# Expert tokens gathered once at compact positions, copied per expert, with the next expert's gate and up ahead of down

## The chip, the cores and the metric

The kernel runs on one core of a Trainium2 chip. The metric is the time of one execution on the device in microseconds (us). Before the change it is 1259.6 us, the median of three runs (1256.33 to 1261.21). Engines are named as in the profile: PE (TensorE; PEld is its weight load), DVE (VectorE), ACT (ScalarE), POOL (GpSimd) and SP (SyncE, which here only issues DMAs).

## What is computed

One inference step of two layers over 384 tokens (128 context and 256 latent ones) of 1024 channels. Layer 0 is an attention and Hyena mixer, layer 1 a recurrent block. Behind each stands a mixture of 16 experts, which is where the change lies. Of the reference:

```python
N_EXPERTS = 16; TOP_K = 2; D_EXPERT = 512; D_MODEL = 1024
def moe(h, router_w, router_b, w_gate, w_up, w_down):
    scores = jax.nn.sigmoid((h @ router_w).astype(jnp.float32))
    ...  # best of 4 groups of experts, then the two best experts in it: idx, w
    gates = jnp.sum(jax.nn.one_hot(idx, N_EXPERTS, dtype=jnp.float32) * w[..., None], axis=-2)
    hid = jnp.einsum('bld,edf->blef', h, w_gate)
    up = jnp.einsum('bld,edf->blef', h, w_up)
    act = jax.nn.silu(hid) * up * gates[..., None].astype(h.dtype)
    return jnp.einsum('blef,efd->bld', act, w_down)
...
x = x + g2 * moe(h, router_w, router_b, moe_w_gate[l], moe_w_up[l], moe_w_down[l])
```

Each token goes to two experts, so 768 rows are spread over 16 experts, 48 on average. Everything is float32; TensorE runs such a matmul as two records in the profile (a transpose is one record).

## The kernel before, in words

Every engine has its own program, written by hand, in order, with semaphores between engines. No planner moves anything; an engine that waits holds up all that stands behind it in its program.

**Weights.** An expert has 2048 KB each of gate, up and down weights. SBUF holds two experts (buffers `wg`, `wu`, `wd`, each for b = 0 and 1, expert e in b = e % 2). SP loads them in `experts(l)` (L300 to L313): for each expert in turn it waits until gate has last read its buffer (`g_used`), issues the gate load, waits for `gu_used` and issues the up load, waits for `dn_used` and issues the down load. `dn_used[b]` is raised by ACT in `y_out` (L1126), when the down matmuls of an expert have ended. The loads of experts 0 and 1 are issued before the routing is known; the first of the others waits for expert 0.

**Routing.** DVE computes the two experts of each token. A few small matmuls give each token's position within its expert (`posm`) and each expert's number of tokens (`counts`), L1447 to L1456; `pos_ready` then releases all engines. If an expert has more than 128 tokens (2 x CAP), a dense branch runs (not touched, apart from where the largest count is kept). Otherwise each expert is worked in one half of 64 slots (CAP), or, if it has more than 64 tokens, in two halves.

**One expert on PE** (`body`, L749 to L761), for each half:
1. gate and up (L709): 32 matmuls, 64 token columns as weights, 256 weight columns moving, from the gathered and transposed tokens `hTg`.
2. the gather of the next expert (L679): 6 matmuls, a 0/1 matrix `place` (token by slot) as weights and the tokens `h` moving in pieces of 512 columns. It leaves rows (slots by channels) in PSUM. DVE makes `place` for one expert in `places` (L1501, three instructions).
3. two transposes of the expert's activation (L724), which ACT (silu, L1105) and DVE (product with up, L1512) have made from PSUM.
4. four transposes of the next expert's gathered rows (L692), after ACT has copied them to SBUF (L1071). ACT then copies the transposed tokens into `hTg` (L1086).
5. down (L741): 8 matmuls of 512 columns, once ACT has copied the transposed activation (L1115). ACT copies the result out (`y_out`, L1136), and POOL stores it to DRAM (L443, L447).

After the last expert POOL gathers each token's two rows from DRAM, and DVE sums them with their gates.

## Time and profile before

| | |
|---|---|
| median of the runs | 1259.6 us |
| the profiled execution's own time | 1257.61 us |
| its span, first to last instruction | 1255.7 us |
| PE busy | 1097.1 us (87%) |
| DVE, ACT, POOL busy | 344.1, 262.3, 117.9 us |
| mean granted TensorE clock, as a share of full speed | 0.946 |
| bytes moved by DMA | 321.56 MB, 256 GB/s over the span |
| gate, up and down loads | 32 each of 2048 KB |

The two expert stages take somewhat over two fifths of the span: each runs from its first gate and up matmul (at 431.91 us in layer 0, at 949.02 us in layer 1) to its last down. Busy time says little by itself: it averages over stages with different limits. The timelines and the windows of one stage show what ends last there, and the DMA queue's rows when a load was issued and how long it took to land.

### The profile page before, as it was taken

How to read it: one execution, taken by the hardware profiler on the slowest of the kernel's cores; microseconds unless marked ns; L12 is line 12 of the kernel's file. 1: busy time of each engine (PE TensorE's matmuls, PEld its weight loads, DVE VectorE, ACT ScalarE, POOL GpSimd, SP SyncE). 2: the span in 40 equal slices, each digit the busy share in tenths (PEclk: the TensorE clock that was granted, in tenths of full speed). 3: DMA queues.
4: the chain of work that ended last, by engine and by line, in shares of the span. 5: the costliest groups of instructions: out<-in, count | busy, mean ns of one | idle time of the engine just before them, and what ended most of it. 6: DMA issues, size and time to landing. Idle time of an engine off the chain costs nothing.

```text
span 1255.7 us, 15427 instructions
## 1 busy us (share of the span) xinstructions
PE 1097.1 (87%) x5766; PEld 563.0 (45%) x5767; DVE 344.1 (27%) x741; ACT 262.3 (21%) x494; POOL 117.9 (9%) x188
## 2 busy tenths in 40 slices
PE   4898999888998899999999659997889999999980
PEld 1233555435456344544444235553354445544440
DVE  3622310555646300000000064575530000000004
ACT  1130100100501021111111051890101111111112
POOL 5012410011000000000000230000000000000002
PEclk9899999988997899999999879998969999999995
DMA  8789491347646479999999552211286999779964
GB/s 309 261 301 277 191 297 67 117 168 270 238 165 247 177 291 354 390 328 413 413 400 363 191 207 69 68 65 67 77 326 221 408 413 413 255 256 352 413 246 159
DMA packets 118412, 321.56 MB, mean 256 GB/s; under 512 B 8680, under 2 KB 9769, under 8 KB 111642
## 3 DMA queue, kind: packets, MB, share of 16 engines
q1 hardware_dynamic: 105584, 286.32, 60.7%
q0 software_dynamic: 10016, 32.64, 7.8%
q10 hardware_dynamic: 2762, 1.92, 0.5%
q8 instruction: 33, 0.54, 0.2%
q14 instruction: 17, 0.14, 0.0%
HBM read 304.50 MB, written 16.36 MB: 256 GB/s over the span
## 4 chain that ended last, share of the span: by engine, by line
PE 72%; DMA 8%; DVE 8%; ACT 6%; issue 3%; DVEq 2%; SPq 0%; ACTq 0%; POOL 0%; POOLq 0%
PE ps L709 21%; PE ps L477 20%; PE ps L741 11%; PE ps L679 8%; PE ps L608 7%; DMA mods<-in_ada_w 2%; PE ps L692 2%; DMA W<-in_a_in_w 2%; ACT mods L1071 2%; PE ps L507 2%; DMA W<-in_ada_w 1%; DMA mods<-in_hy_d 1%; PE ps L494 1%; DMA W<-y_rows,row_i 1%; DVE h L1356 1%
## 5 line engine op out<-in xcount | busy, mean ns | idle before, releaser
L709 PE MATMUL ps<-W,mods 128*64 128x256 f32 x2432 | 268.0, 379 | 2.3 <-ACT mods L1086 2.3
L709 PEld LDWEIGHTS ps<-W,mods 128*64 128x64 f32 x2432 | 174.6, 137 | 103.0 <-issue 19.9
L477 PE MATMUL ps<-hT,W 128*128 128x384 f32 (+1 forms) x596 | 201.0, 497 | 5.9 <-ACT hT L1035 3.4
L1512 DVE TENSOR_TENSOR mods<-mods,ps 128x256 f32<-128x256 f32 x38 | 15.5, 420 | 522.3 <-ACT mods L1105 522.3
L477 PEld LDWEIGHTS ps<-hT,W 128*128 128x128 f32 x596 | 113.7, 192 | 93.6 <-issue 12.2
L741 PE MATMUL ps<-W,mods 128*64 128x512 f32 x608 | 139.2, 604 | 1.7 <-issue 1.7
L679 PE MATMUL ps<-h,E 128*64 128x512 f32 x456 | 107.4, 612 | 6.4 <-issue 6.4
L608 PE MATMUL ps<-W,hT 128*128 128x512 f32 x192 | 86.0, 605 | 10.3 <-DVE hT L1724 9.2
L447 POOL DMA_DIRECT2D y_rows<-mods x52 | 27.3, 525 | 596.4 <-ACT mods L1136 594.2
L741 PEld LDWEIGHTS ps<-W,mods 128*64 128x64 f32 x608 | 41.2, 138 | 77.0 <-issue 77.0
L608 PEld LDWEIGHTS ps<-W,hT 128*128 128x128 f32 x192 | 36.5, 194 | 58.1 <-issue 56.6
L679 PEld LDWEIGHTS ps<-h,E 128*64 128x64 f32 x456 | 33.4, 141 | 62.0 <-issue 57.7
L1071 ACT ACTIVATE mods<-ps 128x512 f32<-128x512 f32 x38 | 22.0, 596 | 112.7 <-PE ps L679 112.7
L477 PE MATMUL ps<-h,W 128*128 128x512 f32 (+2 forms) x120 | 38.6, 484 | 7.6 <-DVE h L1316 6.1
L1105 ACT ACTIVATE mods<-ps 128x256 f32<-128x256 f32 x32 | 12.2, 382 | 149.7 <-PE ps L709 149.7
L568 PE MATMUL ps<-const 128*128 128x512 f32 x70 | 39.3, 718 | 2.8 <-ACT mods L1136 1.2
L692 PE MATMUL ps<-const,mods 128*128 128x128 f32 x152 | 23.6, 284 | 19.6 <-ACT mods L1071 19.6
L477 PE MATMUL ps<-W 64*128 64x128 f32 (+5 forms) x180 | 34.7, 387 | 4.0 <-DVE W L1587 4.0
L1136 ACT ACTIVATE mods<-ps 128x512 f32<-128x512 f32 x32 | 19.1, 596 | 88.1 <-PE ps L741 88.1
L507 PE MATMUL ps<-mods,scT 128*2 128x512 f32 x192 | 26.3, 629 | 9.2 <-DMA mods<-in_ada_w 9.2
L477 PEld LDWEIGHTS ps<-W 64*128 64x128 f32 (+2 forms) x180 | 24.7, 200 | 21.1 <-issue 10.6
L592 PE MATMUL ps<-const,h 128*128 128x128 f32 x72 | 12.5, 339 | 22.9 <-DVE h L1347 19.9
(257 smaller groups left out, 939.5 us busy)
## 6 DMA issues: line engine op xcount, KB each, us to landing
W<-in_moe_w_gate SPq DMA_DIRECT2D x32, 2048.0 KB, 12.5
W<-in_moe_w_up SPq DMA_DIRECT2D x32, 2048.0 KB, 15.0
W<-in_moe_w_down SPq DMA_DIRECT2D x32, 2048.0 KB, 12.2
mods<-in_ada_w SPq DMA_DIRECT2D x30, 1024.0 KB, 5.0
W<-in_ada_w SPq DMA_DIRECT2D x18, 1024.0 KB, 8.7
W<-in_a_in_w SPq DMA_DIRECT2D x6, 2048.0 KB, 14.5
mods<-mod_rows POOLq DMA_DIRECT2D x4, 2048.0 KB, 13.1
W<-in_c_in_w SPq DMA_DIRECT2D x4, 2048.0 KB, 9.1
```

The source lines that it names most:

```text
L447: pool.dma_start(dst[0, a, :, 0:1, :], y_h[64 * a:64 * a + 64, b, 0:1]).then_inc(q[f"y_st{b}"], 16)
L477: last = nc.tensor.matmul(out, a, b, start=(i == 0), stop=(i == len(pairs) - 1))
L507: last = nc.tensor.matmul(ps[32 * j:32 * j + 2, 7 - b % 2, :], lhs, ada_w1[p % 2][:, j * 512:(j + 1) * 512], start=(k == 0), stop=(k == KD ...
L568: nc.tensor.matmul(ps[:, bank, :], ident, const[:, 0:512], start=True, stop=True)
L608: m_ = nc.tensor.matmul(ps[:, t, :], catT[:, k, c * P:(c + 1) * P], wout[:, k, half * 512:(half + 1) * 512], start=first and k == ks[0], s ...
L679: last = nc.tensor.matmul(ps[64 * dh:64 * dh + 64, B_G[r], :], place[:, b, c, r * CAP:(r + 1) * CAP], h[:, c, 512 * dh:512 * dh + 512], st ...
L692: last = nc.tensor.transpose(ps[:, B_G[r], P * j:P * j + P], rows_g[:, r, P * j:P * j + P], ident)
L709: last = nc.tensor.matmul(ps[64 * fh:64 * fh + 64, B_GU[r], col:col + 256], hTg[:, r, 2 * (k % 4) + k // 4, :], w[:, k, 256 * fh:256 * fh ...
L741: last = nc.tensor.matmul(ps[64 * dh:64 * dh + 64, B_DN[r], :], actT_h[:, r, k % 2, 64 * (k // 2):64 * (k // 2) + 64], wd[b][:, k, 512 * d ...
L1071: return A(rows_g[:, r, :], ps[:, B_G[r], :], ACT.Copy)
L1136: A(y_h[:, b, 0, :], ps[:, B_DN[0], :], ACT.Copy).then_inc(q["y_ev"], 1)
L1512: return V.tensor_tensor(act_h[:, r, :], silu_h[:, r, :], ps[:, B_GU[r], 256:512], ALU.mult)
```

## The change

The gather is done once for all experts. The tokens of all 16 experts get compact positions, expert after expert (the position in the expert plus the sum of the counts before it, `off_a`): 768 slots. A gather unit `u` handles 256 slots and half of the channels: it takes pieces of `h` (128 tokens by 128 channels) as weights and the 0/1 matrix `place` (128 tokens by 256 slots) as the moving operand, so the tokens arrive in PSUM already transposed, and ACT copies them to `hTc`. Six units make a layer: two ahead of the first gate and up, one behind it, three within the first experts. DVE makes `place` for 256 slots (`places(j)`, two passes, one for each of a token's two experts). For each expert DVE then copies its 64 or 128 columns from `hTc`, at an offset read from `counts`, into one of two buffers `hTg` (`staged`); expert 0 reads `hTc` itself. The transposes of gathered rows and both ACT copies per expert are gone. `body` on PE is written in another order, and ACT and DVE follow it. SP's and POOL's programs are as before (POOL reads the largest count elsewhere).

The core of the diff (buffers, counters and the start values of semaphores left out):

```diff
-                    def gather(e, b, n):
-                        pe.wait_ge(q["p_ready"], e + 1)
-                        pe.wait_ge(q["g_ev"], e + 1)
...
+                    def gather(u):
+                        pe.wait_ge(q["p_ready"], u // 2 + 1)
+                        pe.wait_ge(q["pc_ev"], (1, 1, 2, 4, 5, 6)[u])
+                        for k in range(4):
+                            bank, col = 2 * (u == 1) + k // 2, 2 * P * (k % 2)
                             for c in range(TC):
+                                last = nc.tensor.matmul(ps[:, bank, col:col + 2 * P], h[:, c, P * (4 * (u % 2) + k):P * (4 * (u % 2) + k) + P],
+                                                        place[:, u // 2 % 2, c, :], start=(c == 0), stop=(c == TC - 1))
+                        last.then_inc(q["pc_mm"], 1)
...
-                        pe.wait_ge(q["g_ev"], e + 2)
+                        if isinstance(e, int) and e == 0:
+                            pe.wait_ge(q["pc_ev"], 3)
+                        else:
+                            pe.wait_ge(q["st_ready"], e)
                         pe.wait_ge(q["act_ready"], e + 1)
...
-                    def body(i, last=False):
+                    def body(i, gathers=(), last=False):
                         n = [count(i * 2), count(i * 2 + 1)]
                         for b in range(2):
                             e = i * 2 + b
-                            more = not (last and b == 1)
-                            n_next = n[1] if b == 0 else count(e + 1) if more else None
-                            gate_up(i, b, n[b])
-                            if more:
-                                gather(e + 1, 1 - b, n_next)
                             act_transposes(e, n[b])
-                            if more:
-                                gather_transposes(e + 1, n_next)
+                            if not (last and b == 1):
+                                gate_up(i + b, 1 - b, count(e + 1))
+                            if b < len(gathers):
+                                gather(gathers[b])
                             down(i, b, n[b])
-                    n_first = count(0)
-                    gather(0, 0, n_first)
-                    gather_transposes(0, n_first)
-                    with pe.Fori(0, NBODY - 1) as i:
+                    gather(0)
+                    gather(1)
+                    gate_up(0, 0, count(0))
+                    gather(2)
+                    body(0, gathers=(3, 4))
+                    body(1, gathers=(5,))
+                    with pe.Fori(2, NBODY - 1) as i:
                         body(i)
```

On ACT, `rows` and the old `gathered` go; the new `gathered(u)` is one copy of 1024 columns, and `body` is `transposed_act(e)`, `silu(e + 1)`, `gathered`, `y_out(e)`. On DVE:

```diff
+                V.tensor_tensor_scan(inc_a, ones[:, 0:NE], cnt_a, 0.0, ALU.mult, ALU.add)
...
+                V.tensor_tensor(off_a, inc_a, cnt_a, ALU.subtract)
...
+                    def places(j):
+                        if j > 1:
+                            v.wait_ge(q["pc_mm"], 2 * j - 2)
                         for c in range(TC):
+                            V.tensor_scalar(place[:, j % 2, c, :], slot2, slot_j[j][:, 0, c:c + 1], None, ALU.is_equal)
+                        v.drain()
+                        for c in range(TC):
+                            last = V.scalar_tensor_tensor(place[:, j % 2, c, :], slot2, slot_j[j][:, 1, c:c + 1],
+                                                          place[:, j % 2, c, :], ALU.is_equal, ALU.add)
                         last.then_inc(q["p_ready"], 1)
+                    def staged(e, b):
...
+                            if not isinstance(e, int) or e >= 3:
+                                v.wait_ge(q["gu_mm"], e)
+                        def half(r):
+                            o = v.value_load(counts[0:1, bass.ds(e + NE, 1)], min_val=0, max_val=2 * T - CAP * r)
+                            return V.tensor_copy(hTg[b][:, r], hTc[:, :, :, bass.ds(o + CAP * r, CAP)])
...
                             if not (last and b == 1):
-                                places(e + 1, 1 - b)
-                            act_(e)
+                                act_(e + 1)
+                            if not last:
+                                staged(e + 2, b)
```

Three places of the engines' orders. In a branch pair the first row of matmuls is the second half (more than 64 tokens), the other the first half. On PE, in the loop over experts of layer 0, before (L709 gate and up, L679 gather, L724 transposes of the activation, L692 of the gathered rows; down, L741, follows):

```order
L709 MATMUL ps<-W,mods 64x256 x32
L682 COMPARE_AND_BRANCH
L679 MATMUL ps<-h,E 64x512 x6
L682 UNCONDITIONAL_BRANCH
L679 MATMUL ps<-h,E 64x512 x6
L727 COMPARE_AND_BRANCH
L724 MATMUL ps<-const,mods 128x128 x2
L727 UNCONDITIONAL_BRANCH
L724 MATMUL ps<-const,mods 128x128 x2
L694 COMPARE_AND_BRANCH
L692 MATMUL ps<-const,mods 128x128 x4
L694 UNCONDITIONAL_BRANCH
```

And after, in the changed file's line numbers (L719 transposes of the activation, L704 gate and up, L736 down):

```order
L722 COMPARE_AND_BRANCH
L719 MATMUL ps<-const,mods 128x128 x2
L722 UNCONDITIONAL_BRANCH
L719 MATMUL ps<-const,mods 128x128 x2
L676 TENSOR_LOAD counts
L709 COMPARE_AND_BRANCH
L704 MATMUL ps<-W,hT 64x256 x32
L709 UNCONDITIONAL_BRANCH
L704 MATMUL ps<-W,hT 64x256 x32
L740 COMPARE_AND_BRANCH
L736 MATMUL ps<-W,mods 64x512 x8
L740 UNCONDITIONAL_BRANCH
```

The gather and its transposes have left the loop, and the gate and up of the next expert now stand between the transposes and the down of this one.

On PE, ahead of the loop in layer 0, before (gather and transposes of expert 0, then the loop):

```order
L669 TENSOR_LOAD counts
L682 COMPARE_AND_BRANCH
L679 MATMUL ps<-h,E 64x512 x6
L682 UNCONDITIONAL_BRANCH
L679 MATMUL ps<-h,E 64x512 x6
L694 COMPARE_AND_BRANCH
L692 MATMUL ps<-const,mods 128x128 x4
L694 UNCONDITIONAL_BRANCH
L692 MATMUL ps<-const,mods 128x128 x4
L766 UNCONDITIONAL_BRANCH
```

And after (L685 is the gather):

```order
L685 MATMUL ps<-E,h 128x256 x24
L676 TENSOR_LOAD counts
L709 COMPARE_AND_BRANCH
L704 MATMUL ps<-W,mods 64x256 x32
L709 UNCONDITIONAL_BRANCH
L704 MATMUL ps<-W,mods 64x256 x32
L685 MATMUL ps<-E,h 128x256 x12
```

Two units of 12 matmuls now stand ahead of the first gate and up, and a third behind it.

On DVE, behind the branch in layer 0, before (L1501 makes the first expert's matrix):

```order
L1466 UNCONDITIONAL_BRANCH
L1501 TENSOR_SCALAR E<-const,E 128x128 x3
L1528 TENSOR_SCALAR E<-const 128x48
L1530 TENSOR_TENSOR E<-E 128x48
L1533 TENSOR_TENSOR E<-E 128x48
```

And after (L1483 and L1486 are the two passes of `places`, for units 0 and 1, then for 2 and 3):

```order
L1447 UNCONDITIONAL_BRANCH
L1529 COPY E<-const 128x128
L1530 TENSOR_SCALAR E<-const 128x128
L1531 MEMSET mods 128x2x4x64
L1532 TENSOR_TENSOR E<-E 128x48
L1534 TENSOR_TENSOR E<-E 128x96
L1536 TENSOR_REDUCE E<-E 128x6
L1539 TENSOR_SCALAR E<-E 128x6 x2
L1483 TENSOR_SCALAR E<-E 128x256 x3
L1486 SCALAR_TENSOR_TENSOR E<-E 128x256 x3
L1483 TENSOR_SCALAR E<-E 128x256 x3
L1486 SCALAR_TENSOR_TENSOR E<-E 128x256 x3
```

The first gather now waits for eight more rows of DVE's work than before.

## Rows read from the trace of the kernel before

**Rows 1.** Chain that ended last, the page's part 4, shares of the span by engine:

```profile
PE 72%; DMA 8%; DVE 8%; ACT 6%; issue 3%; DVEq 2%; SPq 0%; ACTq 0%; POOL 0%; POOLq 0%
```

**Rows 2.** Groups of instructions by line: busy us, mean ns, idle before and its releaser:

```profile
L709 PE MATMUL ps<-W,mods 128*64 128x256 f32 x2432 | 268.0, 379 | 2.3 <-ACT mods L1086 2.3
...
L679 PE MATMUL ps<-h,E 128*64 128x512 f32 x456 | 107.4, 612 | 6.4 <-issue 6.4
...
L692 PE MATMUL ps<-const,mods 128*128 128x128 f32 x152 | 23.6, 284 | 19.6 <-ACT mods L1071 19.6
...
L608 PE MATMUL ps<-W,hT 128*128 128x512 f32 x192 | 86.0, 605 | 10.3 <-DVE hT L1724 9.2 <-DVE W L1613 0.7 <-DVE hT L1634 0.4
...
L1011 ACT ACTIVATE h<-x 128x1024 f32<-128x1024 f32 x12 | 12.6, 1052 | 59.3 <-DVE x L1387 56.6 <-DVE x L1464 2.8
...
L1365 DVE COPY hT<-ps 128x512 f32<-128x512 f32 x6 | 3.9, 686 | 9.4 <-PE ps L592 9.4
```

**Rows 3.** Timeline of TensorE, ordinary expert: start us, us, instructions, idle before:

```profile
576.65 7.08 PE L709 MATMUL ps<-W,mods 128*64 128x256 f32 x64
583.56 2.74 PE L679 MATMUL ps<-h,E 128*64 128x512 f32 x12
...
587.83 3.65 PE L741 MATMUL ps<-W,mods 128*64 128x512 f32 x16
591.32 7.08 PE L709 MATMUL ps<-W,mods 128*64 128x256 f32 x64
```

**Rows 4.** Timeline of TensorE, the ends of both stages and a second half:

```profile
431.91 7.13 PE L709 MATMUL ps<-W,mods 128*64 128x256 f32 x64 [1.23 <-ACT mods L1086]
...
449.98 13.98 PE L709 MATMUL ps<-W,mods 128*64 128x256 f32 x128
...
701.57 0.44 PE L724 MATMUL ps<-const,mods 128*128 128x128 f32 x2 [1.49 <-DVE mods L1512]
...
702.79 5.28 PE L741 MATMUL ps<-W,mods 128*64 128x512 f32 x16 [0.78 <-issue]
...
949.02 7.13 PE L709 MATMUL ps<-W,mods 128*64 128x256 f32 x64 [1.09 <-ACT mods L1086]
...
1220.00 3.65 PE L741 MATMUL ps<-W,mods 128*64 128x512 f32 x16 [0.90 <-issue]
```

**Rows 5.** Windows: us, busy of PE, PEld, DVE, ACT, POOL, clock, DMA share, GB/s:

```profile
575.00:590.00 15.00, 14.43 (x102) 7.23 (x100) 1.01 (x4) 2.51 (x5) 1.04 (x2) 1.00 1.04 413
```

**Rows 6.** Timeline of SyncE's queue: two up loads issued:

```profile
583.82 2.03 SPq L311 DMA_DIRECT2D W<-in_moe_w_up  x1
...
598.48 3.06 SPq L311 DMA_DIRECT2D W<-in_moe_w_up  x1
```

**Rows 7.** DMA issues at 583.82, 598.48 and 386.66: KB, us to landing:

```profile
W<-in_moe_w_up SPq DMA_DIRECT2D x1, 2048.0 KB, 16.0
...
W<-in_moe_w_up SPq DMA_DIRECT2D x1, 2048.0 KB, 17.2
...
W<-in_moe_w_gate SPq DMA_DIRECT2D x1, 2048.0 KB, 8.5
```

**Rows 8.** Waits of SyncE's queue: us in total, times, longest:

```profile
SPq L313 <- ACTq L1126: 209.2, 28, 14.1
```

**Rows 9.** Timeline of VectorE and TensorE at the first gather of layer 0:

```profile
419.67 0.68 DVE L1501 TENSOR_SCALAR E<-const,E 128x128 f32<-128x128 f32 x3 [0.93 <-issue]
...
423.68 5.39 PE L679 MATMUL ps<-h,E 128*64 128x512 f32 x12 [3.04 <-issue]
```

**Rows 10.** Windows, columns as above: granted clock behind TensorE's pauses:

```profile
700.10:702.75 2.65, 0.44 (x2) 0.20 (x2) 0.42 (x1) 0.77 (x2) 0.00 (x0) 0.99 0.08 32
...
702.80:706.10 3.30, 3.30 (x8) 1.00 (x10) 0.00 (x0) 0.00 (x0) 0.00 (x0) 0.50 0.00 0
...
423.70:429.10 5.40, 5.37 (x12) 1.22 (x12) 0.29 (x2) 0.00 (x0) 0.00 (x0) 0.50 0.00 2
```

More of the change, by code:

```diff
@@ new lines, in build @@
+        y_h = hT_t[:, 0:2048].rearrange("p (b r n) -> p b r n", b=2, r=2)
+        place = E[:, 1024:2560].rearrange("p (b c n) -> p b c n", b=2, c=TC)
+        slot2 = E[:, 2704:2704 + 2 * P]
+        hots = E[:, 192:384].rearrange("p (a z) -> p a z", a=2)[:, :, 0:48].rearrange("p a (c e) -> p a c e", c=TC)
+        slot_t = E[:, 704:800].rearrange("p (a c e) -> p a c e", a=2, c=TC)
+        slot_j = [E[:, 800 + 8 * i:806 + 8 * i].rearrange("p (a c) -> p a c", a=2) for i in range(3)]
+        cnt_a, inc_a, off_a = (E[:, 832 + 16 * i:848 + 16 * i] for i in range(3))
@@ L234, in build @@
-        cnt_f = E[0:1, 2608:2608 + NE + 1]
+        counts = ctx.enter_context(nc.sbuf_tensor("counts", [1, 2 * NE + 1], mybir.dt.int32))
+        cnt_f = E[0:1, 2608:2608 + 2 * NE + 1]
         y_d = nc.dram_tensor("y_rows", (NE * 2 * CAP, D), FP, kind="Internal").ap()
@@ L432, in moe_pool @@
                 pool.wait_ge(s["pos_ready"], l + 1)
-                with pool.If(pool.value_load(counts[0:1, NE:NE + 1]) <= 2 * CAP):
+                with pool.If(pool.value_load(counts[0:1, 2 * NE:2 * NE + 1]) <= 2 * CAP):
                     with pool.Fori(0, NBODY) as i:
@@ L620, in moe @@
                     mm(ps[:, c, 0:NE], [(ones, R["t1"][:, a, :]) for a in range(c)] + [(tri, R["t1"][:, c, :])])
-                mm(ps[0:1, 3, 0:NE], [(ones[:, 0:1], R["t1"][:, a, :]) for a in range(TC)]).then_inc(s["pos_mm"], 1)
+                mm(ps[:, 3, 0:NE], [(ones, R["t1"][:, a, :]) for a in range(TC)]).then_inc(s["pos_mm"], 1)
                 keep_clock(3, 7)
                 pe.wait_ge(s["pos_ready"], l + 1)
-                with pe.If(pe.value_load(counts[0:1, NE:NE + 1]) > 2 * CAP):
+                with pe.If(pe.value_load(counts[0:1, 2 * NE:2 * NE + 1]) > 2 * CAP):
                     with pe.Fori(0, NBODY) as i:
@@ L1043, in moe @@
                 act.wait_ge(s["pos_ready"], l + 1)
-                with act.If(act.value_load(counts[0:1, NE:NE + 1]) > 2 * CAP):
+                with act.If(act.value_load(counts[0:1, 2 * NE:2 * NE + 1]) > 2 * CAP):
                     with act.Fori(0, NBODY) as i:
@@ L1136, in y_out, with body @@
                         A(y_h[:, b, 0, :], ps[:, B_DN[0], :], ACT.Copy).then_inc(q["y_ev"], 1)
-                    def body(i, first=False, last=False):
+                    def body(i, gathers=(), first=False, last=False):
                         for b in range(2):
                             e = i * 2 + b
-                            silu(e, b)
-                            if not (last and b == 1):
-                                rows(e + 1)
                             transposed_act(e)
                             if not (last and b == 1):
-                                gathered(e + 1)
+                                silu(e + 1, 1 - b)
+                            if b < len(gathers):
+                                gathered(gathers[b])
                             y_out(i, b, first)
-                    rows(0)
                     gathered(0)
-                    body(0, first=True)
-                    with act.Fori(1, NBODY - 1) as i:
+                    gathered(1)
+                    silu(0, 0)
+                    gathered(2)
+                    body(0, gathers=(3, 4), first=True)
+                    body(1, gathers=(5,))
+                    with act.Fori(2, NBODY - 1) as i:
                         body(i)
@@ L1159, in _ @@
                 act.sem_inc(q["de_actT"], 2)
-                act.sem_inc(q["g_ev"], 1)
+                act.sem_inc(q["pc_ev"], 1)
                 act.sem_inc(q["tr_ev"], 1)
@@ L1464, in gated_sum @@
                     V.tensor_tensor(x[:, c, :], x[:, c, :], total[:, c, :], ALU.add).then_inc(s["moe_x"], 1)
-                with v.If(v.value_load(counts[0:1, NE:NE + 1]) > 2 * CAP):
+                with v.If(v.value_load(counts[0:1, 2 * NE:2 * NE + 1]) > 2 * CAP):
                     V.memset(acc, 0.0)
@@ L1540, in moe @@
                     v.drain()
-                    with v.Fori(0, NBODY - 1) as i:
+                    staged(1, 1)
+                    places(2)
+                    act_(0)
+                    body(0)
+                    body(1)
+                    with v.Fori(2, NBODY - 1) as i:
                         body(i)
```

102 lines of the change are left out of this document (44 added, 58 removed).

## The prediction, made before the changed kernel ran

> **What bounds the kernel now.** I read the chain that ended last first: 72% of the span is TensorE [rows 1]. Then the timeline of an ordinary expert (one of at most 64 tokens) in the expert stage [rows 3]: gate and up (L709) start at 576.65, the gather at 583.56, down (L741) at 587.83, the next gate and up at 591.32. So gate and up take 6.9 us, down takes 3.5, a period 14.7, and TensorE is the engine that never waits long. The reader should then look at what runs beside it. The windows view gives 413 GB/s and a DMA share of 1.04 in that stretch [rows 5]: the queues are full. SyncE issues the up loads of two neighbouring experts at 583.82 and 598.48 [rows 6], and they land 16.0 and 17.2 us later [rows 7], at 599.8 and 615.7. That is **15.9 us per expert for the loads against 14.7 for TensorE**. The loads fall behind with every ordinary expert and catch up only at experts with a second half, whose gate and up alone take 14.0 (449.98 in [rows 4]). The timeline has six such runs of 128 records: experts 1, 5 and 12 of layer 0, 7, 8 and 9 of layer 1. Since none holds over 128 tokens, the changed branch is the one that runs. A stage lasts from 431.91 to 702.79 + 5.28, 276.2 us, in layer 0, and from 949.02 to 1220.00 + 3.65, 274.6 us, in layer 1 [rows 4].
>
> **What goes and what comes on TensorE.** The gathers and their transposes go: 107.4 + 23.6 us busy over both layers [rows 2]. In comes, for each layer, six gathers of 12 matmuls, each two records of 256 columns on 128 weights. L608 is the nearest row: 192 records of 512 columns in 86.0 us, 0.448 each, so 0.224 for 256 columns. A gather is 24 x 0.224 = 5.4 us, six are 32 a layer, 65 in all. TensorE loses 66 us of work, and the short waits for ScalarE's two copies per expert too. An ordinary expert would then need 6.9 + 3.5 + 0.5 = 10.9 us. That is far under 15.9, so what is late next is the load of the weights, and the question is when loads are issued.
>
> **What the new order does to the loads.** SyncE's program is unchanged and in order: gate, up, down load of one expert after the other, each waiting for its buffer. Its longest wait is already that of the down load, 209.2 us [rows 8]. Before, down of e stood ahead of gate and up of e+1. Now it stands behind. So the down load of e+2 is issued only when down of e ends, after gate and up of e+1, and the gate and up loads of e+3, whose buffers are by then free, stand behind it in SyncE's queue and leave with it. Loads now leave as a burst of three, once per expert, at the end of down. A burst needs 15.9 us; the first load into an empty queue lands after 8.5 [rows 7], where 2.1 MB at 413 GB/s are 5.1, so an empty queue costs 3.4. After a burst lands, TensorE does gate and up, then down, and only then issues the burst after the one now under way: 6.9 + 3.5 + 0.7 for start and issue = 11.1 us. The queue stays full if that is under 15.9 - 3.4 = 12.5; above it the queue is empty for the difference.
>
> **The start.** Ahead of the first gather VectorE now has three more small steps before the branch and eight small ones, a fill and twelve 256-wide ones (six for each half of slots) behind it, of which the first six must end. Three 128-wide ones take 0.68 [rows 9], 512 wide takes 0.69 [rows 2]; I estimate 0.23 for a small one, 0.37 for 256. 11 x 0.23 + 0.5 + 6 x 0.37 = 5.2 where 0.68 stood: the matrix is ready at about 425 instead of 420.4. The gather starts near 425 instead of 423.68 (where TensorE was late by itself). Two gathers at full clock are 10.8; the first 4 us run at half clock, as the one of before did ([rows 10], 0.50), which costs 2; a ScalarE copy of 1024 columns costs 1.05 [rows 2] and 0.6 of start. First gate and up: 425 + 10.8 + 2 + 1.6 = 439.4, **7.5 us later**. Bounds 5 (no half clock) and 12 (half clock throughout). I take it for both layers.
>
> **The sum for a layer**, from the first gate and up. Until the first down ends: 6.9, a gather 5.4, 0.5, gate and up of expert 1 (13.9 in layer 0, 6.9 in layer 1), a gather 5.4, 3.5: 35.6 and 28.6. Only the gate and up loads of expert 2 went ahead; now the first full burst leaves: 8.5 + 5.1 + 5.1 = 18.7. Twelve more at 15.9: 190.8 (the last down load alone lands meanwhile). Then the last gate and up 7.3, down of expert 14 3.5, transposes 0.44, 0.78 (702.79, [rows 4]), last down 3.5: 15.5. Together 260.6 and 253.6; with the start 268.1 and 261.1, against 276.2 and 274.6: **-8.1 and -13.5**, if the queue never empties. It does:
> Layer 0: the second burst leaves 20.0 after the first (0.8, 6.9, a gather 5.4, the second half's down 6.9), empty for 20.0 + 3.4 - 18.7 = 4.7; the third comes 0.6 late; gate and up of experts 5 and 12 make 11.1 into 18.0, 5.5 each. 16.3.
> Layer 1: 1.2 and 2.8 at the gathers; the three in a row 5.5, 5.0, 5.0. 19.5.
> At full clock that is +8.2 and +6.0, or +14.
>
> **The clock.** An ordinary expert now waits 15.9 - 11.1 = 4.8 us for its weights. In the trace TensorE idled 1.49 and 0.78 around the last transposes of layer 0, and the down behind it ran at 0.50, the 1.2 GHz level, for 5.28 instead of 3.65 [rows 4, 10]. So each wait costs about 1.6 us of the work behind it. 11.1 + 1.6 = 12.7 is 0.2 over the limit of 12.5; a spell twice as long would be 1.8 over. Some nine experts a layer wait so. Bounds: 0 and 9 x 1.8 = 16 per layer. I take 0.3 x 9 + 1.6 for the last expert = 4 per layer, nearest to the one row. +8.
> The Trainium skill, TensorE: Matmul & The Clock Gate, section "HAM oscillation — how this bites in real kernels", says that matmul bursts parted by DMA waits each begin at the lower clock. That speaks against this change: by it the sum is 1280, and if a wait of 4.8 us left the clock alone it would be 1272. The trace agrees in its one case, with 0.50.
> DMA: Bandwidth & Descriptors of the Trainium skill, section "Anatomy of one DMA — SWDGE (gpsimd) path", has about 2 us as the fixed cost of a transfer on another engine's path; by it the gaps above would be some 12 us smaller in sum, 1268. Here the first load of the stage shows 3.4 [rows 7], so the row is used.
>
> **What is hidden.** The copy of an expert's columns into its buffer (VectorE, L1365's 0.69 for 512 columns, twice with a second half) follows silu and the product, about 1.4 after gate and up; with its loads of counts and offset it ends some 3 us after, while down and transposes take 3.9. Cover gone, it would add under 1 us where TensorE does not wait for loads anyway. ScalarE loses two 0.60 copies per half. POOL's stores are as before.
>
> **Total.** Profiled execution of before: 1257.6 (span 1255.7), 2.0 under the median of the three runs. 1257.6 + 14 + 8 = **1280 us**, slower by 1.7%.
>
> **Rivals.**
> A, faster: the queue never empties. One mechanism: the burst's 3.4 us vanish because bursts overlap. Then -8.1 - 13.5 = -22: 1236. It decides where TensorE's 11.1 (12.7 with the clock) stays under 15.9 less the true fixed cost; for it, loads under way show no fixed cost in [rows 7]; against it, second halves exceed any such limit (18.0). Chance 0.08.
> B, faster still: the loads are no limit and TensorE alone counts: 16 transposes, 19 halves of 10.4 and four gathers after the first gate and up are 229, with 7.5 of start 236 against 276 and 275: 1179. Against it: 413 GB/s [rows 5] would have to be passed. Chance 0.02.
> C, no change: half of the gaps, little of the clock: 1257.6 + 4 = 1262. Chance 0.12.
> D, worse: two spells of low clock for each waiting expert, or copies late at the second halves: +14 + 2 x 14 = 1300. Chance 0.13.
> My forecast: 0.65.
>
> **Range and chances.** Low end: gaps smaller by 1.4 each (nine of them, 12), clock at no cost (8): 1260, I take 1262, since both at once are unlikely. High end: half of D and a start of 10: 1298. What can be told from no change is about 0.5%, 6.3 us. Slower by more: forecast and D, 0.78. Within: C, 0.12. Faster: A and B, 0.10.
>
> **What would show it.** Right: first gate and up near 439 and 956; the three loads issued together at each end of down; TensorE's largest idle time before gate and up ended by the DMA of W, 3 to 5 us per ordinary expert; an expert period near 16; stretches of clock 0.50 in the stage; the DMA share about 1 but with holes at second halves. Wrong: gate and up waiting for VectorE's copy, a period under 15, or a clock of 1.00 throughout.

## The result and the profile after

The changed kernel takes **1294.7 us** (median of 4 runs, 1291.4 to 1298.4), the kernel before 1259.7 (1256.3 to 1261.2): a ratio of 1.028, 95% interval 1.025 to 1.032. The forecast was slower, 1280, range 1262 to 1298. The profiled execution, the slowest of the four, took 1298.4 with a span of 1296.6, so its span is 40.9 us longer than that of before. The rows below say where these lie.

The chain that ended last, the page's part 4, answers to [rows 1]:

```profile
PE 55%; DMA 26%; DVE 9%; ACT 4%; issue 3%; DVEq 2%; SPq 1%; POOL 0%; ACTq 0%; POOLq 0%
```

TensorE's share fell from 72% to 55%, and that of transfers rose from 8% to 26%. The groups by line (busy us, mean ns of one, idle just before and its releaser) answer to [rows 2]; L704 is gate and up (L709 before), L736 down, L685 the new gather:

```profile
L704 PE MATMUL ps<-W,hT 128*64 128x256 f32 x1280 | 160.9, 416 | 51.8 <-DMA W<-in_moe_w_up 51.8
...
L704 PE MATMUL ps<-W,mods 128*64 128x256 f32 x1152 | 143.3, 413 | 33.9 <-DMA W<-in_moe_w_up 30.6
...
L685 PE MATMUL ps<-E,h 128*128 128x256 f32 x288 | 66.3, 389 | 4.3 <-DVE E L1486 4.3
```

Two things are to be seen. Gate and up waited 2.3 us in all before, and now 82.4 for the up load (51.8 + 30.6). And the same 2432 records, which were busy for 268.0 us, are now busy for 160.9 + 143.3 = 304.2: they run at a lower clock (granted 0.87 in the middle of the stage, in the windows below).

TensorE's timeline of layer 0, in the middle of the stage, answers to [rows 3] (start us, us, instructions, idle before and its releaser):

```profile
572.45 9.97 PE L704 MATMUL ps<-W,hT 128*64 128x256 f32 x64 [5.66 <-DMA W<-in_moe_w_up]
582.25 3.60 PE L736 MATMUL ps<-W,mods 128*64 128x512 f32 x16
...
589.14 8.47 PE L704 MATMUL ps<-W,mods 128*64 128x256 f32 x64 [2.92 <-DMA W<-in_moe_w_up]
...
606.36 10.08 PE L704 MATMUL ps<-W,hT 128*64 128x256 f32 x64 [4.95 <-DMA W<-in_moe_w_up]
...
622.41 8.81 PE L704 MATMUL ps<-W,mods 128*64 128x256 f32 x64 [2.17 <-DMA W<-in_moe_w_up]
```

A period was 14.7 us. Now it is (622.41 - 572.45) / 3 = 16.7, each of these gate and ups begins behind a wait of 2 to 6 us for its weights, and its row shows 8.5 to 10.1 us in place of 7.1 (6.9 from its start to the next one's).

SyncE's queue in the same stretch answers to [rows 6], the landings of the first three of these loads (KB, us from issue) to [rows 7]:

```profile
551.98 0.37 SPq L320 DMA_DIRECT2D W<-in_moe_w_down  x1
552.55 0.37 SPq L316 DMA_DIRECT2D W<-in_moe_w_gate  x1
553.01 5.14 SPq L318 DMA_DIRECT2D W<-in_moe_w_up  x1
...
566.50 0.37 SPq L320 DMA_DIRECT2D W<-in_moe_w_down  x1
```

```profile
W<-in_moe_w_down SPq DMA_DIRECT2D x1, 2048.0 KB, 10.0
...
W<-in_moe_w_gate SPq DMA_DIRECT2D x1, 2048.0 KB, 14.5
...
W<-in_moe_w_up SPq DMA_DIRECT2D x1, 2048.0 KB, 19.1
```

The three loads leave within 1.0 us, at the end of a down (other bursts of the layer take up to 1.6), and land at 562.0, 567.1 and 572.1. The wait that holds them is SyncE's for the down buffer, against 209.2 in [rows 8]:

```profile
SPq L320 <- ACTq L1100: 351.8, 28, 28.1
```

Two windows show what that does to the bytes that the queues move (us, busy of PE, PEld, DVE, ACT, POOL, granted clock, DMA share, GB/s):

```profile
444.00:474.00 30.00, 30.00 (x214) 20.64 (x212) 1.60 (x4) 4.65 (x7) 0.00 (x0) 1.00 0.38 141
...
560.00:640.00 80.00, 59.54 (x362) 29.46 (x360) 4.24 (x10) 7.11 (x16) 5.40 (x10) 0.87 1.02 392
```

and the same two in the kernel before:

```profile
444.00:474.00 30.00, 28.72 (x204) 15.08 (x204) 1.34 (x5) 5.54 (x12) 1.09 (x2) 1.00 0.77 284
...
560.00:640.00 80.00, 76.79 (x532) 38.49 (x528) 5.33 (x20) 14.06 (x28) 5.24 (x10) 1.00 1.04 413
```

At the start of the stage (first window) the queues carry half of what they did; in the middle (second) 392 GB/s where they carried 413, and the granted clock is 0.87 where it was 1.00. The starts and the ends of the two stages answer to [rows 4]:

```profile
439.13 7.13 PE L704 MATMUL ps<-W,mods 128*64 128x256 f32 x64 [1.56 <-issue]
...
725.45 3.65 PE L736 MATMUL ps<-W,mods 128*64 128x512 f32 x16 [1.38 <-ACT mods L1089]
...
978.06 7.13 PE L704 MATMUL ps<-W,mods 128*64 128x256 f32 x64 [1.57 <-issue]
...
1260.94 3.65 PE L736 MATMUL ps<-W,mods 128*64 128x512 f32 x16 [1.27 <-ACT mods L1089]
```

From these the 40.9 us split without a remainder. Layer 0 starts 439.13 - 431.91 = 7.2 later and its stage takes 290.0 instead of 276.2, +13.8. Layer 1 starts 8.0 later beyond layer 0's 21.0, and takes 286.5 instead of 274.6, +11.9. So **15 us are the later starts and 26 the longer stages**.

### The profile page after: what moved, and what is told of

Same layout as the page of the kernel before. It is cut to its first block, busy times and chain, and to the rows that moved or that the text cites. A ratio compares the mean times of both kernels' runs of the same rounds, so it can differ in the third digit from the quotient of the medians.

```text
span 1296.6 us, 14606 instructions
## 1 busy us (share of the span) xinstructions
PE 1076.8 (83%) x5446; PEld 595.7 (46%) x5447; DVE 356.4 (27%) x741; ACT 231.0 (18%) x430; POOL 117.7 (9%) x188
## 4 chain that ended last, share of the span: by engine, by line
PE 55%; DMA 26%; DVE 9%; ACT 4%; issue 3%; DVEq 2%; SPq 1%; POOL 0%; ACTq 0%; POOLq 0%
PE ps L484 18%; DMA W<-in_moe_w_up 18%; PE ps L704 15%; PE ps L615 7%; PE ps L736 6%; PE ps L685 4%; DMA mods<-in_ada_w 4%; DMA W<-in_a_in_w 2%; PE ps L514 1%; DMA mods<-in_hy_d 1%; PE ps L501 1%; DMA W<-y_rows,row_i 1%; PE ps L599 1%; DVE h L1332 1%; DVE W L1443 1%
## 5 line engine op out<-in xcount | busy, mean ns | idle before, releaser
L704 PE MATMUL ps<-W,hT 128*64 128x256 f32 x1280 | 160.9, 416 | 51.8 <-DMA W<-in_moe_w_up 51.8
L484 PE MATMUL ps<-hT,W 128*128 128x384 f32 (+1 forms) x596 | 198.2, 491 | 5.7 <-ACT hT L1029 3.0
L704 PE MATMUL ps<-W,mods 128*64 128x256 f32 x1152 | 143.3, 413 | 33.9 <-DMA W<-in_moe_w_up 30.6
L704 PEld LDWEIGHTS ps<-W,hT 128*64 128x64 f32 x1280 | 104.4, 151 | 104.4 <-issue 70.0
L736 PE MATMUL ps<-W,mods 128*64 128x512 f32 x608 | 136.4, 593 | 2.7 <-ACT mods L1089 2.7
L704 PEld LDWEIGHTS ps<-W,mods 128*64 128x64 f32 x1152 | 89.4, 149 | 84.5 <-issue 50.8
L454 POOL DMA_DIRECT2D y_rows<-hT x52 | 27.3, 525 | 686.4 <-ACT hT L1110 684.2
L736 PEld LDWEIGHTS ps<-W,mods 128*64 128x64 f32 x608 | 43.8, 137 | 76.3 <-issue 73.0
L685 PE MATMUL ps<-E,h 128*128 128x256 f32 x288 | 66.3, 389 | 4.3 <-DVE E L1486 4.3
L685 PEld LDWEIGHTS ps<-E,h 128*128 128x128 f32 x288 | 55.0, 194 | 16.7 <-DVE E L1486 6.3
L484 PEld LDWEIGHTS ps<-W 64*128 64x128 f32 (+2 forms) x180 | 25.9, 207 | 21.5 <-issue 11.2
L1110 ACT ACTIVATE hT<-ps 128x512 f32<-128x512 f32 x32 | 19.1, 596 | 80.5 <-PE ps L736 80.5
```

The costliest lines, as they stand in the source:

```text
L454: pool.dma_start(dst[0, a, :, 0:1, :], y_h[64 * a:64 * a + 64, b, 0:1]).then_inc(q[f"y_st{b}"], 16)
L484: last = nc.tensor.matmul(out, a, b, start=(i == 0), stop=(i == len(pairs) - 1))
L685: last = nc.tensor.matmul(ps[:, bank, col:col + 2 * P], h[:, c, P * (4 * (u % 2) + k):P * (4 * (u % 2) + k) + P], place[:, u // 2 % 2, c, ...
L704: last = nc.tensor.matmul(ps[64 * fh:64 * fh + 64, B_GU[r], col:col + 256], tok[:, k // 4, k % 4, :], w[:, k, 256 * fh:256 * fh + 256], st ...
L736: last = nc.tensor.matmul(ps[64 * dh:64 * dh + 64, B_DN[r], :], actT_h[:, r, k % 2, 64 * (k // 2):64 * (k // 2) + 64], wd[b][:, k, 512 * d ...
L1110: A(y_h[:, b, 0, :], ps[:, B_DN[0], :], ACT.Copy).then_inc(q["y_ev"], 1)
```

## Experiments

The theory: down of e now frees its buffer behind gate and up of e+1, while SyncE still asks for that buffer first, so loads leave late and in bursts, and the queue runs empty. The rivals: the lower clock is what costs; or the loads were at their limit in any order.

### 1. The loads in TensorE's new order

```diff
-    for each e:  wait g_used, load gate e; wait gu_used, load up e; wait dn_used, load down e
+    load_gu(0, 0)                        # wait g_used, load gate; wait gu_used, load up
+    with sp.Fori(0, NBODY - 1) as i:
+        load_gu(i, 1); load_dn(i, 0)     # load_dn: wait dn_used, load down
+        load_gu(i + 1, 0); load_dn(i, 1)
+    load_gu(NBODY - 1, 1); load_dn(NBODY - 1, 0); load_dn(NBODY - 1, 1)
```

> The changed kernel (1294.7 us) with one edit, in SyncE's program: the loads are issued in the order gate e+1, up e+1, down e, which is the order in which TensorE now uses and frees the buffers. Work on TensorE, VectorE and ScalarE is untouched. Theory (the burst: the wait for the down buffer, which now is freed last, holds back the gate and up loads behind it, and the time lost is that of an empty load queue): gate and up loads leave at the end of gate and up, the queue does not run empty, and the gate and up of experts 2 to 15 follow at 15.9 us or faster where weights lie ready. From the first gate load of a layer (443 in layer 0) 14 experts x 15.9 + 3.4 puts the last weights at 670 and the last down of layer 0 at about 681 to 690 instead of 729.1: 40 to 48 us less per layer, in all 1200 to 1220. Rival 1 (the clock: TensorE falls to its lower clock at each wait, and that, not the queue, is what costs): the waits of some 5 us per expert are still there, so gate and up stay at 8.5 to 10.1 us, and the time stays within 10 us of 1294.7. Rival 2 (the engine was only ever waiting for bytes: 413 GB/s is the limit): the loads were already at the limit and the order of them changes nothing, 1294.7.

Measured: **1225.2** (1223.9 to 1225.6; before 1258.9; ratio 0.973, 0.970 to 0.976). That is 69 us less than the changed kernel, and faster than the kernel before. The start and end of layer 0's stage, and the middle, from TensorE's timeline (gate and up are L715 here, down L747):

```profile
437.87 7.13 PE L715 MATMUL ps<-W,mods 128*64 128x256 f32 x64 [1.56 <-issue]
...
564.53 7.13 PE L715 MATMUL ps<-W,mods 128*64 128x256 f32 x64
...
579.86 9.69 PE L715 MATMUL ps<-W,hT 128*64 128x256 f32 x64 [4.40 <-DMA W<-in_moe_w_up]
...
595.89 8.51 PE L715 MATMUL ps<-W,mods 128*64 128x256 f32 x64 [2.54 <-DMA W<-in_moe_w_up]
611.55 8.81 PE L715 MATMUL ps<-W,hT 128*64 128x256 f32 x64 [3.35 <-DMA W<-in_moe_w_up]
...
688.06 3.65 PE L747 MATMUL ps<-W,mods 128*64 128x512 f32 x16 [1.39 <-ACT mods L1100]
```

The stage takes 253.8 us instead of 290.0. Until 575 no gate and up waits for weights. From then on the period is (611.55 - 579.86) / 2 = 15.8, that of the loads. The windows of this run:

```profile
444.00:474.00 30.00, 30.00 (x208) 20.21 (x204) 1.60 (x4) 4.84 (x8) 0.00 (x0) 1.00 0.92 343
...
560.00:640.00 80.00, 66.32 (x446) 35.40 (x444) 4.67 (x11) 6.68 (x15) 5.26 (x10) 0.87 1.04 413
```

In the first, the queues carry 343 GB/s where the changed kernel has 141. The second is the more telling: the clock is 0.87 as in the changed kernel, gate and up take 8.5 to 9.7, and yet the queues carry 413 GB/s without a hole. So in this stretch, where loads do not wait for TensorE, the lower clock alone costs nothing. Rival 1 expected within 10 us of 1294.7 and rival 2 no change: both fall as whole explanations. The theory expected a little too much: the end of layer 0, 691.7, lies just behind the 681 to 690 expected, the layer gains 37.4 us instead of 40 to 48, and the time lies 5 us above the 1200 to 1220. The edit changes two things at once: gate and up loads leave by the end of gate and up and not of down, so at least a down (3.6 us) earlier, and they land ahead of the down load, not behind it. How the 69 us divide between the two is not shown.

### 2. The new gathering in the old order

```diff
-    act_transposes(e); gate_up(e + 1); gather(...); down(e)
+    gate_up(e); gather(...); act_transposes(e); down(e)
```

ScalarE's and VectorE's steps follow in the same order.

> One part of the change alone: the new gathering by compact positions and the copies per expert stay, but TensorE, ScalarE and VectorE work through an expert in the old order (gate and up of e, transposes of e, down of e), so that down of e again stands ahead of gate and up of e+1. SyncE's program is as in both kernels. Theory (the order is what costs, the gathering is what saves): gate and up loads of e+2 leave at the end of gate and up of e, and the queue stays full, but TensorE now waits at each expert for silu, product and copy, some 2.3 us, so that an ordinary expert takes 6.9 + 1.5 + 0.4 + 0.8 + 3.5 = 13.1 us, under the 15.9 of its loads, and one with a second half about 25. The stage of layer 0 then ends near 690 to 705 instead of 729.1: 1225 to 1250 in all. Rival (the copies per expert or the later start are what costs, not the order): the time stays above 1275.

Measured: **1266.4** (1262.5 to 1268.0; ratio 1.006, 1.004 to 1.007). That is neither the theory's 1225 to 1250 nor the rival's 1275 and more. The order is worth 28 us, but the gathering by itself gains nothing. From TensorE's timeline:

```profile
440.39 7.13 PE L704 MATMUL ps<-W,mods 128*64 128x256 f32 x64 [1.59 <-issue]
...
589.46 7.08 PE L704 MATMUL ps<-W,mods 128*64 128x256 f32 x64
...
598.05 0.44 PE L719 MATMUL ps<-const,mods 128*128 128x128 f32 x2 [1.51 <-DVE mods L1514]
599.26 3.65 PE L736 MATMUL ps<-W,mods 128*64 128x512 f32 x16 [0.78 <-issue]
602.75 7.08 PE L704 MATMUL ps<-W,hT 128*64 128x256 f32 x64
```

An ordinary expert takes 13.3 us as worked out (13.1), under the loads' 15.9, and gate and up hardly wait. But the stage starts 8.5 us later than before, and the last down of layer 0 begins at 708.47 and ends at 712.1, 4 us behind the 708.1 of before ([rows 4], 702.79 + 5.28). The expectation left out a term: behind the first gate and up stand four more gathers of 5.45, 21.8 us, and TensorE has no waits there that could absorb them. 440.4 + 13 x 13.3 + 3 x 25 = 688.3, and with the gathers 710.1, where 712.1 was found.

### 3. The clock held by dummy matmuls

```diff
     act_transposes(e, n[b])
+    if not gathers:
+        with pe.If(n[b] <= CAP):
+            keep_clock(4, 7)      # four 128x512 matmuls into unused bank 7
     gate_up(i + b, 1 - b, count(e + 1))
```

> The changed kernel with one edit on TensorE: ahead of gate and up of the next expert, from the third expert of a layer on and only behind ordinary experts, four matmuls of 128x512 into an unused bank, 3.6 us at full clock, in a wait that lasts some 5 us. The loads and their order are untouched. Theory (my sum: gaps in the queue cost 14 over the kernel before at full clock, the clock the rest): gate and up go from 8.5 to 10.1 back to 6.9 us, the period from 16.8 to about 15.9, and the time is near 1272. If the gaps alone cost more than I worked out, gate and up fall to 6.9 and the time lies between 1272 and 1295, the difference to 1272 being the gaps' error. Rival (the clock costs nothing because TensorE waits for weights anyway): 1295, or some us more where a dummy ends after the weights have landed.

Measured: **1284.3** (1283.1 to 1285.4; ratio 1.020, 1.017 to 1.023): 10 us less than the changed kernel, 12 more than the theory's 1272. The edit leaves out the experts whose bodies hold gathers, so the first dummies stand ahead of the sixth expert's gate and up (at 527.86 in layer 0) and not from the third expert on. The middle of layer 0:

```profile
585.58 7.13 PE L704 MATMUL ps<-W,mods 128*64 128x256 f32 x64 [2.27 <-DMA W<-in_moe_w_up]
...
601.23 7.13 PE L704 MATMUL ps<-W,hT 128*64 128x256 f32 x64 [1.29 <-DMA W<-in_moe_w_up]
...
617.35 7.13 PE L704 MATMUL ps<-W,mods 128*64 128x256 f32 x64 [1.75 <-DMA W<-in_moe_w_up]
```

and its window, columns as above:

```profile
560.00:640.00 80.00, 71.63 (x452) 36.27 (x450) 3.39 (x8) 6.83 (x15) 5.40 (x10) 1.00 1.04 413
```

With the clock at 1.00, gate and up take 7.1, the period is 15.9, and the 392 GB/s become 413. So in this order the lower clock does cost: it delays the next burst. By the medians it accounts for some 10 of the 35 us. It may be more: the dummies take some time of their own, which this run does not separate, and not every gate and up got its clock back (514.70, ahead of the first dummies, 9.52 us; 702.77, the last, 8.81).

### 4. Smaller down loads

```diff
-    sp.dma_start(wd[b], wd_d[e])
+    sp.dma_start(wd[b][:, 0:cut, :], wd_d[e][:, 0:cut, :])   # cut = 1 of 4 from the third expert on
```

> The changed kernel with the down load of experts 2 to 15 of each layer cut to a quarter of the matrix (the other three quarters are what lay in the buffer: part of the computation is left out). An expert's loads fall from 15.9 to about 12 us, the order and the moments of issue are untouched. Theory (bytes and their late issue bound an ordinary expert): a burst takes 8.5 + 5.1 - 1.5 = about 12, TensorE's 11.1 between landing and the next burst is above 12 - 3.4, so the queue still runs empty, for 2.5 us or more per expert, and the period is 11.1 + 3.4 = 14.5 or so instead of 16.8: some 50 to 60 us less, 1235 to 1245. Rival (the wait comes from TensorE's low clock, or from VectorE's copies): less than 20 us less.

Measured: **1255.0** (1241.3 to 1256.4): 40 us less than the changed kernel, between the theory's 50 to 60 and the rival's 20, so outside both. Gate and up of the eighth to the thirteenth expert started at 561.39, 576.88, 589.38, 605.60, 619.09 and 635.01: 14.7 us apart on average, near the 14.5 expected, but in turns of 12.5 to 13.5 and 15.5 to 16.2. Fewer bytes shorten the period, by 2.0 us, which the rival does not explain; that their late issue sets the rest is not separated here, and why two neighbours differ was not tested.

### 5. The new order alone, with the old gathers

```diff
+    gate_up(0) ahead of the loop
-    gate_up(e); gather(e + 1); act_transposes(e); gather_transposes(e + 1); down(e)
+    gather(e + 1); act_transposes(e); gather_transposes(e + 1); gate_up(e + 1); down(e)
```

> The kernel before (1259) with the other part of the change alone: its own gathers and transposes stay, but gate and up of e+1 stand ahead of down of e on TensorE, and ScalarE's silu of e+1 ahead of its copy of down of e. SyncE's program is as in both kernels. Theory (an order in which the down buffer is freed last, while SyncE asks for it first, costs time whatever the gathering): loads leave in bursts at the end of down; TensorE does its gather, 2.7, two sets of transposes, 1.1, and waits for two copies, some 1.6, behind the burst and not ahead of it, so an ordinary expert takes 6.9 + 3.5 + 5.4 = 15.8 us instead of 14.7, the clock stays at full speed, and gaps in the queue come behind second halves only: 15 to 20 us more per layer, 1285 to 1300. Rival (the order costs only because the new gathering leaves TensorE waiting at a lower clock): within 8 us of 1259.

Measured: **1301.9** (1299.1 to 1306.6; before 1260.7; ratio 1.034, 1.030 to 1.039). The order costs without the new gathering as well, 2 us more than the theory's 1285 to 1300. One period of TensorE, where L1087 is ScalarE's copy of the gathered columns:

```profile
584.31 7.13 PE L709 MATMUL ps<-W,mods 128*64 128x256 f32 x64 [1.03 <-ACT mods L1087]
591.27 3.60 PE L741 MATMUL ps<-W,mods 128*64 128x512 f32 x16
594.70 2.74 PE L679 MATMUL ps<-h,E 128*64 128x512 f32 x12
...
599.98 7.13 PE L709 MATMUL ps<-W,mods 128*64 128x256 f32 x64 [0.94 <-ACT mods L1087]
```

The period is 15.7 (15.8 worked out). The cause here is another one: down no longer covers ScalarE's copy, and TensorE waits for that copy 29.1 us in sum, for the up load only 3.9. From the groups by line (gate and up):

```profile
L709 PE MATMUL ps<-W,mods 128*64 128x256 f32 x2432 | 276.3, 387 | 35.2 <-ACT mods L1087 29.1
```

From 560 to 640 the granted clock is 1.00.

### 6. More work between landing and burst

```diff
     gate_up(i + b, 1 - b, count(e + 1))
+    if not gathers:
+        keep_clock(4, 7)          # 3.6 us ahead of down
     down(i, b, n[b])
```

> The changed kernel with four dummy matmuls of 128x512 into an unused bank (3.6 us at full clock) between gate and up of e+1 and down of e, from the fifth expert of a layer on. The load order is untouched; only the time between a landing and the next burst grows. Theory (the limit: once TensorE's work between landing and burst is over 12.5 us, each further us is a us of empty queue): 6.9 + 3.6 + 3.5 + 0.7 = 14.7, 2.2 over the limit, a period of about 18.2 instead of 16.7 for some eight waiting experts a layer, and 3.6 more for each of the four experts a layer around second halves: about 26 a layer, 1340 to 1350. Rival (the wait of some 5 us ahead of gate and up swallows the 3.6): the period of ordinary experts stays at 16.7 and only the second halves pay, 8 x 3.6 = 29: 1324 or less.

Measured: **1343.1** (1341.8 to 1344.3), inside the theory's 1340 to 1350 and far above the rival's 1324. TensorE's gate and up:

```profile
591.64 10.10 PE L704 MATMUL ps<-W,mods 128*64 128x256 f32 x64 [4.51 <-DMA W<-in_moe_w_up]
...
609.25 7.13 PE L704 MATMUL ps<-W,hT 128*64 128x256 f32 x64
...
628.80 8.60 PE L704 MATMUL ps<-W,mods 128*64 128x256 f32 x64 [4.85 <-DMA W<-in_moe_w_up]
...
644.91 7.13 PE L704 MATMUL ps<-W,hT 128*64 128x256 f32 x64
```

From 572.42 to 664.35 five periods average 18.4 us (18.2 expected) instead of 16.7. So of the 3.6 us some 1.9 disappear into the waits, about as the theory had it with its limit, and 1.7 do not, although TensorE still waits 4.5 to 4.9 us ahead of every other gate and up. That is the shape of a chain: landing, TensorE's work, burst, landing.

### 7 and 8. The load order again, and an earlier start

Run 7 is experiment 1 once more; run 8 adds this:

```diff
+    V.tensor_copy(slot2[:, 0:P], slot_row)                               # both ahead of the wait for pos_mm
+    V.tensor_scalar(slot2[:, P:2 * P], slot_row, float(P), None, ALU.add)
     v.wait_ge(s["pos_mm"], l + 1)
     ...
     places(0); places(1)
+    V.memset(hTc[:, :, :, 2 * T:SLOTS], 0.0)
```

> The kernel with the loads in the order gate e+1, up e+1, down e once more, beside the next one on the same chip: 1225 as found before, within 4.

> The same as the run before it, and ahead of the first gather VectorE has 1.0 us less to do: the doubled row of slots is built before the wait for the positions, where VectorE idles for 3.68 us, and the zeros behind the last slot are written after the first two gathers' matrices. Theory (VectorE's steps are what puts the first gather off): the first gather of a layer starts 0.9 us earlier, first gate and up too, and a layer whose first seven experts wait for TensorE alone ends as much earlier: 2 us in all, 1223; up to 5 if TensorE keeps its clock through the two first gathers, which take 12.3 and not 10.9 us. Rival: loads bind the end of the stage anyway, no difference.

Measured: 1226.0 (1225.2 to 1226.9; ratio 0.973, 0.970 to 0.976), and **1219.3** (1217.1 to 1228.6; ratio 0.970, 0.965 to 0.975). The first gather and the first gate and up of layer 0 in run 8:

```profile
422.96 10.60 PE L696 MATMUL ps<-E,h 128*128 128x256 f32 x48 [0.71 <-DVE E L1499]
435.12 7.13 PE L715 MATMUL ps<-W,mods 128*64 128x256 f32 x64 [1.56 <-issue]
```

In run 1 first gate and up were at 437.87, with a gather of 12.31 us, in run 7 at 438.46. So it starts 2.8 to 3.3 earlier, but little of that is the edit's. From VectorE's first step behind the positions to the first gather, the part that the edit shortens, it takes 5.9 us (417.08 to 422.96) where runs 1 and 7 take 6.6, so 0.7 less, near the 0.9 expected. The rest came otherwise: the positions were there 2.6 us sooner than in run 7, and run 1's gather took 1.7 longer. The medians are 6.7 apart, one of run 8's four times lies above all of run 7's and the intervals overlap: that this edit gains more than the 0.7 us seen here is not shown. Both beat the kernel before.

### 9. The new order alone with its loads in order

> The kernel with the new order alone (old gathers; 1301.9 measured) and with SyncE's loads in the order gate e+1, up e+1, down e, the edit that took 69 us off the changed kernel. Theory 1 (with the old gathers TensorE itself needs 15.75 us per ordinary expert in this order, as its timeline showed, and loads are late only at second halves): little comes back, 1285 to 1302, and the gain of the load order hangs on the new gathering. Theory 2 (the late bursts are the whole cost of the order): back to the kernel before, 1255 to 1265.

The edit is that of experiment 1, on the kernel of experiment 5. Measured: **1298.1** (1293.1 to 1303.9; ratio 1.031, 1.027 to 1.035), against 1301.9 (1299.1 to 1306.6). The runs overlap, so no gain is shown, as theory 1 had it. An edit that is worth 69 us with the new gathers is worth 4 or nothing with the old ones, since there TensorE's 15.7 us stand in the way. In this run gate and up wait for no weights any more, and for ScalarE's copy as long as in experiment 5:

```profile
L720 PE MATMUL ps<-W,mods 128*64 128x256 f32 x2432 | 279.7, 391 | 34.4 <-ACT mods L1098 30.1
```

Put together (us; the empty cells were not run):

| gathering | order on TensorE | loads gate, up, down of e | loads gate, up of e+1, down of e |
|---|---|---|---|
| old | old | 1259 | |
| new | old | 1266 | |
| old | new | 1302 | 1298 |
| new | new | 1295 (the change) | 1225 |

## Why the prediction came out as it did

**The bound.** TensorE at 14.7 and the loads at 15.9 per expert: this fits. With the change the loads' late issue sets the time; in experiment 1, where loads are on time, an expert takes 10.9 us while weights lie ready (553.67 to 564.53; 10.9 worked out) and 15.8 when the loads bind.

**TensorE's work.** Six gathers of 5.4 us a layer, 65 in all: 66.3 measured.

**The burst.** Right in its shape: three loads within 1.0 to 1.6 us at each end of down, and SyncE's wait for the down buffer up from 209.2 to 351.8 us. Experiments 1 and 6 show that it is the cause. Its **price was too low**. I took 3.4 for an empty queue, from one gate load that landed after 8.5 [rows 7]. Three bursts of layer 0 met an empty queue, at 474.87, 551.98 and 674.90, and their first loads took 8.9, 10.0 and 9.1, which makes 3.8 to 4.9. The limit on TensorE's work is then 11.0 to 12.1 instead of 12.5: its 11.1 at full clock stand at it, and some 12.6 or 14.0 behind a spell of lower clock above it. The kernel before could have told: a burst begins with a down load, and the down loads that met an empty queue there (450.24, 475.24 and 547.59) took 8.9 to 9.9, the gate loads (386.66, 435.80, 460.69, 533.04) 8.2 to 8.5.

DMA: Bandwidth & Descriptors of the Trainium skill, section "Anatomy of one DMA — SWDGE (gpsimd) path", has about 2 us of fixed cost for a transfer on another engine's path. The loads of this case, on SyncE's queue, show 3.8 to 4.9 instead.

**The start.** First gate and up at 439.13 (439.4 predicted), and 8.0 us later in layer 1 (7.5 taken): near, and in layer 0 by luck, since two errors cancel.

```profile
417.04 3.28 PE L484 MATMUL ps<-E,const 128*128 128x16 f32 x18 [1.46 <-DVE gates L1415]
...
426.94 10.63 PE L685 MATMUL ps<-E,h 128*128 128x256 f32 x48 [1.74 <-DVE E L1486]
```

The first gather began at 426.94, 1.9 behind the 425 of my sum: VectorE's steps took 0.5 less than I had, but began 2.5 later than before (420.36 against 417.90), 0.9 from earlier work and 1.6 since the small matmuls for the positions took 3.28 us, at a granted clock of 0.62, where they took 1.72 at 1.00. Then the two gathers took 10.63 at a clock of 1.00, without the 2 us that I had added for 4 us at half clock. No row shows those 4 us: in [rows 10] the gather ran at 0.50 throughout, 5.4 us, and the two first gathers of layer 1 took 12.07 at 0.88. The absolute 956 named for layer 1 missed: it was 978.06, since I had put down the start's shift alone, without the 12 that my own sum gave for layer 0, and layer 1 began behind a layer 0 that had grown by 21.0.

**The sum of a stage.** From the first gate and up to the last down I had 260.6 + 16.3 + 4 = 280.9 in layer 0 and 253.6 + 19.5 + 4 = 277.1 in layer 1. Measured: 290.0 and 286.5, **9.1 and 9.4 more**. Together that is the whole distance of the profiled run from my forecast, 1298.4 to 1280; the median lies 14.7 above it. In layer 0 it divides so: until the first down ends, 474.8 against 474.7, none. From there to gate and up of the fourth expert (496.31) 21.5 instead of 18.7, so 2.8: of this burst the first load took 8.9 instead of 8.5, and the next two landed 5.7 and 6.5 apart (483.8, 489.5, 496.0) instead of 5.1, for a reason not looked into. From there twelve periods to 711.57 take 215.3, where 190.8 + 16.3 + 0.3 x 9 = 209.8 was the sum: 5.5. The end, 17.5 against 17.1: 0.4. The 0.3 that are left are rounding, 4.3 taken as 4.

**The clock: the step that failed in size.** I took one spell of 1.6 us for each wait, almost all of it under the limit, and 4 us per layer. The timeline shows gate and up at 8.5 to 8.8 or 10.0 to 10.1, so 1.4 to 1.7 or 2.9 to 3.0 over 7.1, and since the limit is lower than I had it, little of that is covered. With the clock held (experiment 3) the same twelve periods take from 494.27 to 702.77, 208.5 us, near the 190.8 + 16.3 = 207.1 at full clock. So the gaps at second halves came out right in sum, and the clock is worth 215.3 - 208.5 = 6.8 in these periods where I had 2.7. My rival D, two spells for each waiting expert at 1300, was thus true in part: of the 21 waits for the up load in both layers, five were followed by a gate and up that paid double, twelve by one that paid about once, and four (1.12, 1.35, 3.04 and 3.10 us) by one at full clock.

The one row that I took the 1.6 from shows a case that experiment 2 shows to be rare. There 21 ordinary experts have the same two short pauses, some 1.5 and 0.8 us, around their transposes. In 17 of them down then took 3.65 us, as at full clock, and in four 5.0 to 5.4. So that row could not tell what the longer waits of the change would cost, and that its 1.6 was about the price of a single spell there too was luck.

The Trainium skill, TensorE: Matmul & The Clock Gate, section "HAM oscillation — how this bites in real kernels", has matmul bursts behind DMA waits begin at the lower clock. Here the trace agrees in 17 of the 21 waits (in layer 0 gate and up at 8.5 to 10.1 us behind waits of 2.2 to 5.7), not in the four just named, and it shows 7.1 where the dummies filled the wait.

**What was to be hidden** stayed so: no row of waits has gate and up behind VectorE's copy, and POOL's stores are off the chain (0%).

**The rivals.** A, a queue that never empties, was priced at 1236; the change does not do that, but experiment 1 nearly does (343 GB/s at the start of the stage, 413 in its middle), at 1225. The sum for A had counted the start of the stage with the late first burst still in it; there the gate load of the fourth expert leaves at 461.42 instead of 475.43, and that goes too. B, TensorE alone at 1179, is not reached by any run. C, no change at 1262, lies below all four runs.

## What to carry to other kernels

When work is moved on one engine, lay the order in which buffers come free beside the order in which an in-order load queue waits for them. One wait for the buffer that is freed last holds back every load behind it, and here the same gathering and order cost 35 us with it and gain 34 without it. Taking work off an engine gains only if loads can use the room, and an engine that waits for bursts may also run slower right behind each wait, which delays the next burst.

## What I had not expected of the hardware

**The lower clock is free or costly depending on the load order.** At a clock of 0.87 in the same window, 560 to 640, the changed kernel's queues carry 392 GB/s and those of experiment 1 carry 413.

**A load's issue can last longer than the 5.1 us of a load at 413 GB/s.** With several loads in flight, SyncE's issues in experiment 1 take up to 9.7 us each (1032.07, in layer 1); with few they take 0.37. From the timeline of SyncE's queue:

```profile
464.64 0.37 SPq L317 DMA_DIRECT2D W<-in_moe_w_up  x1
...
573.68 8.53 SPq L317 DMA_DIRECT2D W<-in_moe_w_up  x1
582.30 4.87 SPq L321 DMA_DIRECT2D W<-in_moe_w_down  x1
```

It costs nothing here, since the queues carry 413 GB/s meanwhile. What sets it was not tried.

**The first load into an empty queue took 8.9 to 10.0 us** from issue in the three bursts named above, and the gate load at 443.02, with nothing behind it for 3.3 us, took 9.4, against 8.5 for the load of [rows 7], which itself had two more issued within 1.5 us behind it. So the loads of the burst are not what makes the difference; what does stays open.
